# Pool group: trailing sums taken on VectorE ahead of the u projection, and nine weight transfers issued by ScalarE

### Which function is being tuned?

```python
x = x + 0.5 * swiglu(rms_norm(x), ...)            # first FFN, D 1024, FF 2816
h = rms_norm(x, mix_norm); z = h @ w_in
u, q, k, v = split(z)                             # 512 | 512 | 128 | 128
# pool group, windows 2, 4, 8, 16, one for each 128 columns of u:
d = (trailing sum of u over the window) / min(pos + 1, window) - u
pool_y = (d @ pool_w[group]) * pool_scale
attn_y = sliding_window_sink_attention(rms_norm(q), rms_norm(k), v, sinks)
x = x + concat[rms_norm(pool_y), rms_norm(attn_y)] @ w_out
x = x + 0.5 * swiglu(rms_norm(x), ...)            # second FFN
x = x + sigmoid(rms_norm(x) @ w_ple_gate) * (p @ w_ple_proj)
```

### What was edited?

**Pool group.** The trailing sum is linear, so it can be taken of the normed h before the projection. The changed kernel scales the own 64 tokens and the 16 (`NEAR`) before them on DVE (`near_x`, 128x640), makes the four windows' sums by doubling, each from the one before (`window0` to `window3`), and `finish_window(g)` scales the first 16 own tokens by a constant (`start_scale`), divides by the window and subtracts the token. `project_u(pair, k)` then projects the 64 finished tokens for two groups at a time, each onto its half of the output partitions, 128 columns each. The result has tokens on the partitions, so two turns take the place of the four matmuls with `bands`.

**Statistics.** The reciprocal root for each of the 80 tokens is needed along the free dimension, so one of the four matmuls with `sq_sum` now has `ones` stationary and 80 columns moving, and the four are made after k = 2 of `own_tokens(0)`, not after k = 5.

**Loads.** Nine of the 1 MB loads (chunks 38, 42, ... 70) leave SP's list. ACT issues each at f = 4, 6, ... 20, right ahead of the copy of `part_lo`, when `w_used` has reached 2f + 2 (SP waited for 2f - 2). The transfer of the constants shrinks from 1344 to 1152 words per partition, and one late slot is gone (`HI_LATE` 3 to 2).

```diff
-ACT_SLOTS, HI_LATE = 8, 3
+ACT_SLOTS, HI_LATE = 8, 2
+ACT_LOADS = {4 + 2 * i: 38 + 4 * i for i in range((NF - 4) // 2)}
...
             for c, n, when in LOADS:
...
-                load(c, n, when)
+                if c in ACT_LOADS.values():
+                    continue
+                if when:
+                    sp.wait_ge(w_used, when)
+                load(sp, c, n)
...
                 act.wait_ge(w_used, C_GU1 + 2 * f + 2)
+                if f in ACT_LOADS:
+                    c, n, when = next(x for x in LOADS if x[0] == ACT_LOADS[f])
+                    assert when <= C_GU1 + 2 * f + 2
+                    load(act, c, n)
                 nc.scalar.activation(part_lo[:], ...).then_inc(gu_copied, 1)
...
             act.wait_ge(mix_stat, 1)
-            rsqrt(rstd_nat, bank[STAT_BANK][:, 0:3], D).then_inc(mix_rstd, 1)
+            rsqrt(rstd_near[:], bank[STAT_BANK][:, 8:8 + NEAR + OWN], D).then_inc(near_rstd, 1)
+            rsqrt(rstd_nat, bank[STAT_BANK][:, 0:2], D).then_inc(mix_rstd, 1)
...
-            nc.scalar.activation(u_f[:], bank[U_BANK], ACT.Copy, scale=rstd_nat[:, 1:2]).then_inc(u_ready, 1)
+            nc.scalar.activation(d_rows[:], bank[U_BANK][:, 0:2 * P], ACT.Copy).then_inc(u_ready, 1)
...
+            dve.wait_ge(near_rstd, 1)
+            link(nc.vector.tensor_tensor(near_x[:], h_f[:, :, P - NEAR:TOK],
+                                         rstd_near[:].unsqueeze(1).broadcast_to([P, KD, NEAR + OWN]), ALU.mult))
+            last, back = near_x[:], 1
+            for g in range(G):
+                length = last.shape[2]
+                link(nc.vector.tensor_tensor(window[g][:], last[:, :, length - widths[g]:length],
+                                             last[:, :, length - widths[g] - back:length - back], ALU.add))
+                last, back = window[g][:], 2 * back
+            def finish_window(g):
+                own = window[g][:, :, widths[g] - OWN:widths[g]]
+                link(nc.vector.tensor_tensor(own[:, :, 0:NEAR], own[:, :, 0:NEAR], ..., ALU.mult))
+                nc.vector.scalar_tensor_tensor(own, own, 1.0 / POOL_WINDOWS[g], near_x[:, :, NEAR:NEAR + OWN],
+                                               ALU.mult, ALU.subtract).then_inc(window_ready, 1)
...
-                    if k == HALF + 1:
+                    if k == 2:
                         pe.wait_ge(acc_ready, HALF)
...
+                        nc.tensor.matmul(bank[STAT_BANK][:, 8:8 + NEAR + OWN], ones[:], sq_sum[:, P - NEAR:TOK],
+                                         start=True, stop=True).then_inc(mix_stat, 1)
...
-            def project_u(k):
+            def project_u(pair, k):
...
-                ins = tile(bank[U_BANK], h_f[:, k, LATER], c, k % 2 * COLS, COLS, k == 0, k == KD - 1)
+                pe.wait_ge(window_ready, 2 * pair + 2)
+                for side in range(2):
+                    g = 2 * pair + side
+                    ins = tile(bank[U_BANK][side_rows(side), pair * P:(pair + 1) * P], window[g][:, k, widths[g] - OWN:widths[g]],
+                               c, k % 2 * COLS + g * P, P, k == 0, k == KD - 1)
...
-            for g in range(G):
-                ins = nc.tensor.matmul(bank[D_BANK][:, g * OWN:(g + 1) * OWN], u_f[:, g * P:(g + 1) * P], bands[:, g, :],
-                                       start=True, stop=True)
+            for pair in range(2):
+                cols = slice(pair * P, (pair + 1) * P)
+                ins = turn(bank[D_BANK][:, cols], d_rows[:, cols])
```

More of the change, by code:

```diff
@@ L207, in layer @@
         d_t = at("d_t", [P, G, OWN], rest_at)
-        u_f = at("u_f", [P, COLS], hi_at)
+        near_x = at("near_x", [P, KD, NEAR + OWN], h_at + 6144)
+        rstd_near = at("rstd_near", [P, NEAR + OWN], h_at + 8704)
+        widths = [NEAR + OWN - win for win in POOL_WINDOWS]
+        window_at = (hi_at + 4096, hi_at + 4096 + 4 * KD * widths[0], hi_at + 4096 + 4 * KD * (widths[0] + widths[1]), hi_at)
+        window = [at(f"window{g}", [P, KD, widths[g]], window_at[g]) for g in range(G)]
+        d_rows = at("d_rows", [P, 2 * P], hi_at + 2048)
         q_sq = at("q_sq", [P, NQ, HD], hi_at + 2048)
@@ L255, in layer @@
             sem("mix_stat"), sem("mix_rstd"), sem("proj_done"), sem("proj_kept"))
+        near_rstd, window_ready = sem("near_rstd"), sem("window_ready")
         kh_squared, kh_summed, kh_rstd = sem("kh_squared"), sem("kh_summed"), sem("kh_rstd")
@@ L342, in layer, with load @@
         PIECES = (slice(0, GROUP), slice(GROUP, GROUP + P), slice(GROUP + P, COLS))
+        def load(queue, c, n):
+            src = weights[c * P * CHUNK:(c + n) * P * CHUNK].rearrange("(p n) -> p n", p=P)
+            dst = twice[SLOT[c] // 2][:] if n == 2 else raw[SLOT[c]]
+            queue.dma_start(dst, src).then_inc(raw_loaded[SIGNAL[c]], 16)
         @block.sync
         def _(sp):
[L346 to L352, removed]
             middle = TABLE_ROOM + HALF * TOK
@@ L675, in _ @@
                                     table[HD:P, GAIN_Q:GAIN_Q + 1], None, ALU.mult).then_inc(q_ready, 1)
+            finish_window(2)
+            finish_window(3)
             dve.wait_ge(neg_ready, 1)
@@ L905, in own_tokens @@
                             ins.then_inc(w_used, 1)
-                    if k == HALF + 1:
+                    if k == 2:
                         pe.wait_ge(acc_ready, HALF)
-                        for dst, cols in ((bank[STAT_BANK][:, 0:1], HALO), (bank[STAT_BANK][:, 1:2], LATER),
-                                          (bank[STAT_BANK][0:OWN, 2:3], OWNS), (bank[STAT_BANK][OWN:P, 2:3], OWNS)):
-                            stat_ins = nc.tensor.matmul(dst, sq_sum[:, cols], ones[:, 0:1], start=True, stop=True)
-                        stat_ins.then_inc(mix_stat, 1)
+                        for dst, cols in ((bank[STAT_BANK][:, 0:1], HALO),
+                                          (bank[STAT_BANK][0:OWN, 1:2], OWNS), (bank[STAT_BANK][OWN:P, 1:2], OWNS)):
+                            nc.tensor.matmul(dst, sq_sum[:, cols], ones[:, 0:1], start=True, stop=True)
+                        nc.tensor.matmul(bank[STAT_BANK][:, 8:8 + NEAR + OWN], ones[:], sq_sum[:, P - NEAR:TOK],
+                                         start=True, stop=True).then_inc(mix_stat, 1)
                 if part == 0:
@@ L954, in _ @@
                     ins.then_inc(scored, 1)
-            for k in range(2, KD):
-                project_u(k)
+            for k in range(HALF, KD):
+                project_u(0, k)
+            for k in range(KD):
+                project_u(1, k)
             def turn_probs(i):
@@ L1181, in position_constants @@
     mask = np.where(seen, 0.0, NEG).astype(np.float32)
-    near = back[:, OWN:]
-    bands = np.zeros((P, G, OWN), np.float32)
-    for g, win in enumerate(POOL_WINDOWS):
-        inside = (near >= 0) & (near < win) & (key[OWN:] >= 0)[None, :]
-        count = np.minimum(query + 1, win).astype(np.float32)
-        mean = np.where(inside, np.float32(1.0) / count[:, None], np.float32(0.0))
-        bands[:, g, :] = (mean - (near == 0)).T
-    return np.concatenate([mask, mask]), bands
+    start_scale = [win / np.minimum(query[0:NEAR] + 1, win).astype(np.float32) for win in POOL_WINDOWS]
+    return np.concatenate([mask, mask]), np.tile(np.concatenate(start_scale).astype(np.float32), (P, 1))
 def local_tokens(core):
@@ L1215 @@
         own_p = a["p"][0, 0, core * OWN:(core + 1) * OWN]
-        mask, bands = position_constants(core)
+        mask, start_scale = position_constants(core)
         maps.append({
```

40 lines of the change are left out of this document (24 added, 16 removed).

### Where does the old version spend its time?

How to read it: one execution, slowest core, us unless ns; L and a number is a source line. 1 busy time by engine, 2 the same in 40 slices (tenths; PEclk the granted TensorE clock), 3 DMA queues, 4 the chain that set the end, 5 groups by cost and what they waited for, 6 DMA issues and landing times.

```text
span 271.4 us, 4415 instructions; the slowest of 8 cores (268.2 to 271.4 us)
## 1 busy us (share of the span) xinstructions
PE 262.3 (97%) x1811; PEld 215.5 (79%) x1811; DVE 143.8 (53%) x240; ACT 127.6 (47%) x224; POOL 2.8 (1%) x11
## 2 busy tenths in 40 slices
PE   8888999999999999999999999999999999999992
PEld 8888999999999999999999995667433334666672
DVE  2778998988898989885555344362320101000012
ACT  4858776776767676684444133644202010300031
POOL 0000000000000000000000020000000000000000
PEclk9999999999999999999999999999999999999998
DMA  6989999999999999999999999999999999999921
GB/s 155 324 301 346 330 339 332 348 343 330 343 332 334 328 339 332 342 326 343 330 336 344 349 334 333 328 335 339 327 345 333 336 343 337 336 337 328 318 86 39
DMA packets 14899, 85.93 MB, mean 317 GB/s; under 512 B 1696, under 2 KB 2080, under 8 KB 6816
## 3 DMA queue, kind: packets, MB, share of 16 engines
q1 hardware_dynamic: 14880, 85.66, 94.5%
HBM read 85.39 MB, written 0.26 MB: 316 GB/s over the span
## 4 chain that ended last, share of the span: by engine, by line
PE 88%; DMA 5%; DVE 3%; ACT 1%; SPq 1%; issue 0%; DVEq 0%
PE bank L786 33%; PE bank L873 33%; PE bank L791 18%; DMA twice<-in_weights 5%; PE bank L795 2%; DVE lo L584 1%; SPq L352 1%; PE bank L975 1%; PE bank L951 0%; ACT hi L398 0%; DVE gate_up L610 0%; DVE gate_up L615 0%; PE bank L994 0%; PE bank L989 0%; PE bank L984 0%
## 5 line engine op out<-in xcount | busy, mean ns | idle before, releaser
L786 PE MATMUL bank<-h,hi 128*128 128x384 f32 x352 | 93.1, 350 | 2.9 <-DVE lo L584 1.2
L584 DVE TENSOR_TENSOR lo<-twice,hi 128x1024 fp32r<-128x1024 f32 x66 | 80.3, 1222 | 17.8 <-ACT hi L398 17.4
L398 ACT ACTIVATE hi<-twice 128x1024 fp32r<-128x1024 f32 x65 | 68.1, 1052 | 19.4 <-PE bank L791 16.0
L791 PEld LDWEIGHTS bank<-h,lo 128*128 128x128 f32 x352 | 62.5, 188 | 0.0
L791 PE MATMUL bank<-h,lo 128*128 128x192 f32 x352 | 62.3, 262 | 0.0
L786 PEld LDWEIGHTS bank<-h,hi 128*128 128x128 f32 x352 | 53.8, 192 | 3.7 <-ACT hi L414 1.3
L873 PE MATMUL bank<-twice,h_f 128*64 128x512 f32 (+5 forms) x278 | 53.1, 475 | 0.0
L786 PE MATMUL bank<-act,hi 128*128 128x384 f32 x176 | 47.3, 350 | 0.0
L873 PEld LDWEIGHTS bank<-twice,h_f 128*64 128x64 f32 (+1 forms) x278 | 24.5, 143 | 20.7 <-issue 18.1
L791 PEld LDWEIGHTS bank<-act,lo 128*128 128x128 f32 x176 | 31.9, 188 | 0.0
L791 PE MATMUL bank<-act,lo 128*128 128x192 f32 x176 | 31.8, 262 | 0.0
(11 more groups left out here) (139 smaller groups left out, 162.2 us busy)
## 6 DMA issues: line engine op xcount, KB each, us to landing
twice<-in_weights SPq DMA_DIRECT2D x63, 1024.0 KB, 25.4
raw<-in_weights SPq DMA_DIRECT2D x22, 512.0 KB, 18.3
twice<-in_weights SPq DMA_DIRECT2D x12, 512.0 KB, 14.5
consts<-in_consts SPq DMA_DIRECT2D x1, 672.0 KB, 34.2
table_x<-in_x SPq DMA_DIRECT2D x1, 412.0 KB, 3.7
table_x<-in_x SPq DMA_DIRECT2D x1, 384.0 KB, 5.5
out<-x_nat SPq DMA_DIRECT2D x2, 64.0 KB, 2.0
out<-x_nat SPq DMA_DIRECT2D x4, 32.0 KB, 2.0
```

The source lines that it names most:

```text
L398: nc.scalar.activation(hi_slot(c)[:], raw[SLOT[c]], ACT.Copy).then_inc(w_hi_act, 1)
L584: nc.vector.tensor_tensor(lo[SLOT[c]][:], raw[SLOT[c]], f32(hi_slot(c)[:]), ALU.subtract)\
L786: return nc.tensor.matmul(dst[:, 0:2 * TOK], parts(c, col, P)[0], x.rearrange("p a t -> p (a t)"), start=first, stop=last)
L791: return nc.tensor.matmul(dst[:, 0:TOK], parts(c, col, P)[1], x[:, 0, :], start=False, stop=last)
```

### What were the times without the change?

| | |
|---|---|
| median of 3 runs | 273.23 us (272.88 to 273.28) |
| profiled execution, its own time | 273.26 us |
| its span on the slowest core (core 1) | 271.4 us |
| spans of the 8 cores | 268.2 to 271.4 us |
| PE busy | 262.3 us (97%) |
| weight load busy | 215.5 us (79%) |
| DVE, ACT busy | 143.8 us (53%), 127.6 us (47%) |
| DMA | 85.93 MB, mean 317 GB/s |

### Did it help?

Faster: a run takes 0.6% less time than it did.

The changed kernel takes 271.53 us in the median (271.18 to 271.76), the kernel before 273.07 (272.88 to 273.28): ratio 0.994, 95% interval 0.992 to 0.996, faster by 1.5 us. The profiled execution took 271.76 us; its slowest core is core 1, as before, with 269.8 us against 271.4; in the other two executions other cores were.

A forecast was written before the change was run, and what follows sets the result against it. PE bounds core 1, with the weight stream close behind on the other die. Terms: -2.9 (u) - 0.8 (bands) + 0.5 (statistics) + 1.45 (waits for DVE) = -1.75; 273.26 - 1.75 = 271.5 us, range 270.8 to 272.8.

The forecast's parts named there:

- u: u projections on PE in the mix: 16 pairs at 0.25 us, 4.0 us in place of 6.9, 2.9 less.
- 81 ns a record: Skill's spacing for 128-column matmuls, against 62 to 64 ns in the rows; by it the gain would be 1.45 us.
- Statistics: Statistics matmuls moved to k = 2 of the own tokens on PE: 0.5 us lost, bounds 0.1 and 0.7.
- the uneven halves: PE's column halves at the earlier statistics barrier: the idle half's 0.4 us is caught up later at PE's cost.
- DVE: DVE from near_x to the softmax: reduction of the scores starts at 180.6, 1.3 us late; waits cost PE some 1.4 us.
- rival A: DVE in the mix is not late, so core 5's stream bounds: 271.2 us, at best 270.8; chance 0.12.
- C: Rival: DVE in the mix later than counted, each 1 us costing 1 us at the turn; 272.1 to 272.9; chance 0.12.
- Turns: PE's turns of the probabilities and two short turns replacing bands: ended at 185.05, 1.8 us earlier than 186.85.
- Loads on ACT: Nine weight loads issued by ACT in the first FFN: 0 us effect, as slack catches late copies.
- D: Rival: issues on ACT block it for 3.46 us each in the first FFN; 275.3 us; chance 0.08.
- The stream: Weight loads at the end: core 5 limited to span 269.3, cores 4 to 7 only 0.3 to 1.2 us shorter.
- B: Rival: the weight stream sets the end; ending 1.8 us later it leaves no change, 273.2 us; chance 0.11.

The follow-up runs named there:

- stats_late: Changed kernel with the statistics back behind k = 5 of the own tokens; 275.6 us, ratio 1.011 to the kernel before.
- dve_more: Changed kernel with two more 128x512 operations on DVE ahead of windows 2 and 3; ratio 1.000 to the kernel before.
- hole: Changed kernel with start_scale of windows 2 and 3 moved into DVE's idle 0.6 us; ratio 0.992 to the kernel before.
- sums_only: Changed kernel with all weight loads back in SP's list, pool sums kept; 270.77 us, ratio 0.993 to the kernel before.
- third group: Follow-up runs on the third of three chips, nothing changed by itself; the kernel before had a median of 273.87 us there.
- hole_sp: Changed kernel without loads on ACT and with start_scale of windows 2 and 3 in DVE's idle time; 273.22 us, ratio 0.999.
- second group: Follow-up runs on the second of three chips, with PE's clock lower; the kernel before had a median of 287.28 us there.
- less_pe: Changed kernel with some matmuls late in the second FFN left out, all loads kept; 282.83 us, ratio 0.983; on another chip 274.17 us, 1.002.
- stats_warm: stats_late with twelve matmuls of ones added on PE where it stood waiting; ratio 1.004 in both runs, 275.04 us in the second.
- loads_only: Kernel before with the nine loads issued by ACT and nothing else; 272.97 us, ratio 1.002.

### Why the prediction held, and which steps of it did not

271.53 us was measured and 271.5 forecast. That they agree to 0.03 us is luck: the forecast takes 1.75 us off an execution of 273.26 us, but the kernel before has a median of 273.07, and the gain between the medians is 1.54. The mix itself gained 1.70. By its steps:

**u.** 4.0 us forecast, 4.2 busy measured, and the twelve pairs behind the scores took 2.84 (3.0 forecast). The 81 ns a record that the prediction quotes from the Trainium skill (TensorE: Matmul & The Clock Gate, Back-to-back issue gap) do not hold for this shape: 48 records would have taken 3.9 us. The whole time alone would not have told: the gain of 1.45 us by that price is nearer to the 1.54 between the medians than 1.75 is. The rows decide.

**Statistics.** This is the term that I sized wrong: 0.5 forecast, 0.68 measured (the halo keys and values start at 172.36, 171.68 before), at the upper bound of 0.7. The rows in PE's timeline on core 1, before and after:

```profile
171.68 4.58 PE L873 MATMUL bank<-twice,h_f 128*128 128x256 f32 x18
...
172.36 3.72 PE L916 MATMUL bank<-twice,h_f 128*128 128x256 f32 x16
```

PE did not wait. stats_late, which has the wider matmul but the old place, parts the two: from the start of the own tokens in PE's timeline to the halo it takes 8.09 us, the kernel before 7.84, the changed one 8.51. So the uneven halves cost 0.42, as forecast (0.4), and the 80 columns 0.25 where some 0.1 was left for them.

**DVE.** `near_x` starts at 168.31 (168.0), the sums end at 172.3 (172.0), window 0 at 173.38 (173.1), the halo keys' reduction at 176.54 (176.5), the reduction of the scores at 180.51 (180.6). The 0.3 us by which the sums were late are gone again at `q_f`, which ends at 176.50 (176.5). From the reduction to the last probabilities 3.74 us (3.75). dve_more (1.4 us of instructions, 1.5 us of delay) and hole (0.6 and 0.5) show that this is the path: rival A is out, and C did not come. Of PE's waits one was misplaced: 0.1 to 0.2 us were forecast at `q_f`, where PE came too late to wait, and 0.34 came at the turn of the halo keys.

**Turns.** Ready at 184.25 (184.35), but the last two heads and the two short turns took 0.84 us in place of 0.65, so the turn of x is at 185.15 (185.05). Two misses of 0.1 to 0.2 us cancel in part; the gain on core 1 is 1.70 at the turn of x for 1.75.

**Loads on ACT.** 0 forecast, 0 measured (sums_only against the whole change); each issue took 0.33 us, and PE reached the mix on core 1 at 163.85, as before (163.84). D is out: SP had issues of up to 11.4 us, ACT with its short queue none above 0.38. Their landing was a surprise, below.

**The stream.** Here the details missed. I expected core 5 at 269.3, bound by its loads; it came to 268.1, without a wait. Cores 4 to 7 were to be 0.3 to 1.2 us shorter; they came out 2.2, 1.7 and 1.0 shorter, and core 7 0.7 longer. The waits came on cores 2, 3, 4 and 7, of which 7 had one before. So the lead of one core in one trace says little of the next execution. What held, for the execution traced, is the weaker statement: the floor lies less than 2 us below, and it is not core 1's. That B did not come was a matter of the chip, and so luck: on the third group's, even hole_sp, whose mix is 0.5 us shorter still, gives 0.1%.

**Not seen.** That a wait of 2.4 us on PE also costs the clock. Had the statistics stayed at their old place, the same sum would have come out some 2 us too low, more than the whole gain.

### What carries over to other kernels?

When work moves from PE to another engine, follow that engine's list to the next thing PE asks of it: the gain is PE's saving less that lateness, and here 3.7 us became 1.7. Keep such waits on PE short, since a long one can be paid again in the clock: here that of 2.41 us was, that of 0.92 was not. And when PE and the loads end within 1% of each other, a second saving on PE may give nothing until bytes go too: try the two together, and on more than one chip.

### What did the hardware show that was not expected?

- PE's granted clock fell to 0.50 behind a wait of 2.41 us, and the scores took 2.93 us in place of 1.57. It stayed at 1.00 in dve_more behind a wait of 0.92 us. In the second group it also fell to 0.82 to 0.88 from 172 to 176 us on core 1 of less_pe, dve_more and hole, with PE busy throughout, but stayed at 1.00 in stats_warm; why is open.
- The loads on ACT's queue landed in 11.2 us in the median, SP's of the same size in 23.3, in the same program. The issues to landing by queue (count, KB, median us), core 1 of the changed kernel:

```profile
twice<-in_weights SPq DMA_DIRECT2D x54, 1024.0 KB, 23.3
...
twice<-in_weights ACTq DMA_DIRECT2D x9, 1024.0 KB, 11.2
...
consts<-in_consts SPq DMA_DIRECT2D x1, 576.0 KB, 45.2
```

A short queue passes a long one, and what stands in the long one pays: the constants, though smaller, landed in 45.2 us, in 34.2 before. It is the loads on ACT that do it: the constants landed in 33.3 us in sums_only, which has the smaller transfer alone, and in 47.8 in loads_only, which has the loads and the old size. The Trainium skill (DMA: Bandwidth & Descriptors, Queues, rings and completion order) says that a DMA engine takes turns between the queues that have work for it; the rows agree, and the time shows that it moved nothing: sums_only is as fast.
- POOL beside DVE on SBUF: 0.60 us for an instruction of 0.29.
- The same kernel's last weight load on the `twice` slots was issued 1.0 to 6.4 us apart on two chips, by core.
